# Conformer layer on eight cores: the first two weight units taken tile by tile in four banks, and loaded in halves on ScalarE's DMA queue

## The edit

Unit 1 is taken together with unit 0: each tile of x is multiplied by both units at once, into banks 0 to 3, so `up_first` has four matmuls for each tile instead of two, and the separate passes over banks 2 and 3 are gone. Unit 0 and unit 1 are loaded in halves on ScalarE's queue (first halves of both, then second halves); SyncE's queue begins with the eight tiles of x without weights between them, then unit 2 on. The signals that banks 0 and 1 are done come with the last tile of x.

```diff
-        first_loaded = sem("first_loaded")
+        first_loaded = [sem("first_loaded0"), sem("first_loaded1")]
...
-            load_rows(0)
-            sp.dma_start(w_raw[:, 0, 0:PIECE], a["weights"][0][:, 0:PIECE]).then_inc(first_loaded, 16)
-            load_rows(1)
-            sp.dma_start(w_raw[:, 0, PIECE:UNIT], a["weights"][0][:, PIECE:UNIT]).then_inc(w_loaded[0], 16)
-            for k in range(2, KT):
+            for k in range(KT):
                 load_rows(k)
-            for f in range(1, F_UNITS):
+            for f in range(2, F_UNITS):
...
             def up_first():
 
-                pe.wait_ge(first_loaded, 16)
                 for k in range(KT):
-                    if k == KT // 2:
-                        f_raw_wait(pe, 0)
                     pe.wait_ge(gained_done[k // (KT // 2)], k % (KT // 2) + 1)
-                    for half in range(2):
-                        mm = nc.tensor.matmul(bank(half)[:, 0:HN], w_raw[:, 0, k * P:(k + 1) * P],
+                    for n in range(4):
+                        s, half = DIRECT[n]
+                        if k == 0 and half == 0:
+                            pe.wait_ge(first_loaded[s], 16)
+                        elif k == KT // 2 and half == 0:
+                            f_raw_wait(pe, s)
+                        mm = nc.tensor.matmul(bank(n)[:, 0:HN], w_raw[:, s, k * P:(k + 1) * P],
                                               gained[:, k, half * HN:(half + 1) * HN], start=k == 0, stop=k == KT - 1)
-                mm.then_inc(direct_done, 2)
+                        if k == KT - 1:
+                            mm.then_inc(direct_done, 1)
...
             up_first()
-            for n in range(2, len(DIRECT)):
+            for n in range(4, len(DIRECT)):
                 up_direct(n)
...
             act.dma_start(params[:, gain], a["params"][:, gain]).then_inc(gain_loaded, 16)
+            for s in range(2):
+                act.dma_start(w_raw[:, s, 0:PIECE], a["weights"][s][:, 0:PIECE]).then_inc(first_loaded[s], 16)
+            for s in range(2):
+                act.dma_start(w_raw[:, s, PIECE:UNIT], a["weights"][s][:, PIECE:UNIT]).then_inc(w_loaded[s], 16)
```

## The computation

```python
D_MODEL = 1024; D_FF = 2816; SEQ = 1024

def rms_norm(x, g):
    return x * lax.rsqrt(jnp.mean(x * x, axis=-1, keepdims=True) + EPS) * g

def swiglu_ffn(h, w_up, w_down):
    a, b = jnp.split(h @ w_up, 2, axis=-1)
    return (jax.nn.silu(a) * b) @ w_down

x = x + 0.5 * swiglu_ffn(rms_norm(x, ffn1_norm), ffn1_w_up, ffn1_w_down)
# ... three branches from rms_norm(x, mix_norm), gated, summed, times w_out, added to x
x = x + 0.5 * swiglu_ffn(rms_norm(x, ffn2_norm), ffn2_w_up, ffn2_w_down)
return rms_norm(x, final_norm)
```

## Where the time went without the edit

| | |
|---|---|
| median of 3 runs | 773.6 us (773.15 to 774.09) |
| profiled execution: its own time, its span | 772.43 us, 770.6 us (cores 769.2 to 770.6) |
| PE, DVE, ACT, POOL busy, share of the span | 98%, 84%, 52%, 41% |
| chain that ended last, by engine | PE 75%, DVE 15%, issue 4%, ACT 4%, DMA 1% |
| longest single wait of PE for `x L1716` of DVE, and all three | 2.1 us, 3.0 us |
| PE busy in 46.65 to 200 us | 150.90 of 153.35 us |

### Profiler output for the unedited kernel

How to read it: one execution, slowest core, us unless ns; L and a number is a source line. 1 busy time by engine, 2 the same in 40 slices (tenths; PEclk the granted TensorE clock), 3 DMA queues, 4 the chain that set the end, 5 groups by cost and what they waited for, 6 DMA issues and landing times.

```text
span 770.6 us, 11912 instructions; the slowest of 8 cores (769.2 to 770.6 us)
## 1 busy us (share of the span) xinstructions
PE 751.6 (98%) x4426; PEld 684.8 (89%) x4426; DVE 644.7 (84%) x892; ACT 403.7 (52%) x637; POOL 319.0 (41%) x220
## 2 busy tenths in 40 slices
PE   7999899999999999999999999999999998899996
PEld 5789899999999999999999998999877776688885
DVE  4889779998989898989896689699468889999996
ACT  3543463444443434343434355552356677887885
POOL 0347887968686868686868500100001200000000
PEclk9999999999999999999999999999999999999999
DMA  8257040404040404040403394792049899899991
GB/s 270 89 187 220 4 137 29 146 20 141 24 137 28 138 28 137 28 137 30 137 28 126 88 290 143 251 324 88 27 149 293 290 295 289 265 317 324 324 329 40
DMA packets 41697, 122.29 MB, mean 159 GB/s; under 512 B 3880, under 2 KB 4008, under 8 KB 41384
## 3 DMA queue, kind: packets, MB, share of 16 engines
q1 hardware_dynamic: 38304, 111.95, 45.4%
q10 hardware_dynamic: 3336, 9.59, 3.9%
HBM read 121.00 MB, written 3.15 MB: 161 GB/s over the span
## 4 chain that ended last, share of the span: by engine, by line
PE 75%; DVE 15%; issue 4%; ACT 4%; DMA 1%; POOL 0%; SPq 0%; ACTq 0%; DVEq 0%
PE ps L662 23%; PE ps L664 23%; PE ps L663 23%; DVE w_lo L485 6%; PE ps L848 2%; PE ps L718 2%; ACT w_hi L1135 2%; DMA x<-x_in 1%; DVE x L1716 1%; DVE sums_a L1594 1%; DVE s_lo L543 1%; DVE probs L1862 1%; DVE row_sums L1609 1%; ACT probs L1408 0%; POOL f_lo L549 0%
## 5 line engine op out<-in xcount | busy, mean ns | idle before, releaser
L662 PE MATMUL ps<-s_hi,f_hi 128*128 128x320 f32 x560 | 173.8, 310 | 2.1 <-DVE x L1716 2.1
L663 PE MATMUL ps<-s_lo,f_hi 128*128 128x320 f32 x560 | 173.4, 310 | 0.0
L664 PE MATMUL ps<-s_hi,f_lo 128*128 128x320 f32 x560 | 173.3, 309 | 0.0
L549 POOL TENSOR_TENSOR f_lo<-w_raw,f_hi 128x512 fp32r<-128x512 f32 x84 | 122.6, 1471 | 25.0 <-ACT f_hi L1144 25.0
L662 PE MATMUL ps<-hid_hi,f_hi 128*128 128x320 f32 x352 | 109.5, 311 | 0.3 <-DVE x L1716 0.2
L664 PE MATMUL ps<-hid_hi,f_lo 128*128 128x320 f32 x352 | 108.6, 309 | 0.0
L663 PE MATMUL ps<-hid_lo,f_hi 128*128 128x320 f32 x352 | 108.6, 309 | 0.0
L662 PEld LDWEIGHTS ps<-s_hi,f_hi 128*128 128x128 f32 x560 | 105.7, 189 | 2.5 <-DVE x L1716 2.4
L663 PEld LDWEIGHTS ps<-s_lo,f_hi 128*128 128x128 f32 x560 | 105.7, 189 | 0.1
L664 PEld LDWEIGHTS ps<-s_hi,f_lo 128*128 128x128 f32 x560 | 105.7, 189 | 0.0
L485 DVE TENSOR_TENSOR w_lo<-w_raw,w_hi 128x1024 fp32r<-128x1024 f32 x80 | 97.9, 1245 | 5.2 <-ACT w_hi L1135 3.9
(11 more groups left out here) (224 smaller groups left out, 1546.7 us busy)
## 6 DMA issues: line engine op xcount, KB each, us to landing
w_raw<-weights SPq DMA_DIRECT2D x153, 512.0 KB, 5.7
w_wide<-weights SPq DMA_DIRECT2D x54, 512.0 KB, 7.5
x<-x_in SPq DMA_DIRECT2D x8, 320.0 KB, 8.3
bias_rows<-rel_ext ACTq DMA_DIRECT2D x1, 2560.0 KB
bias<-bias_rows ACTq DMA_DIRECT2D x8, 320.0 KB, 6.3
gates<-b_gate ACTq DMA_DIRECT2D x1, 1536.0 KB, 10.5
mem_tok<-mem_in ACTq DMA_DIRECT2D x1, 1024.0 KB, 5.0
w_raw<-weights SPq DMA_DIRECT2D x2, 256.0 KB, 6.5
```

The lines of the kernel that those rows point to most:

```text
L549: nc.gpsimd.tensor_tensor(f_lo[:, f_slot(p), :], whole_piece(p)[0], f_hi[:, f_slot(p), :].bitcast(F32), ALU.subtract).then_inc(f_lo_done, 1)
L662: nc.tensor.matmul(dst, sh, mh, start=start, stop=False)
L663: nc.tensor.matmul(dst, sh, ml, start=False, stop=False)
L664: return nc.tensor.matmul(dst, sl, mh, start=False, stop=stop)
```

## Timing with the edit

The kernel needs nearly the same time, 0.45% more.

The changed kernel takes 777.44 us (776.03 to 777.72) against 773.66 us before: ratio 1.0045, 95% interval 1.0033 to 1.0058, so it is about 3.5 to 4 us slower. In some runs cores of one die show a lower granted clock and take 10 us longer or more; they are left out of the times here. The profiled execution shows spans of 770.7 to 774.2 us by core, against 769.2 to 770.6 before.

A forecast was written before the change was run, and what follows sets the result against it. VectorE's way to the first factored results, not TensorE, was taken to bound the stretch: at most 2.4 us back less 1.5 for late x leaves 0.9, about 1.0 expected, so 772.6 us, range 771.0 to 774.1.

The forecast's parts named there:

- TensorE alone would gain 2.4 us: First passes while x arrives: four banks (64 records, about 17.6 us) end near 25.2 us instead of 27.6.
- TensorE does not set the end of the stretch: Up to `x L1716` near 88 us: the chain stays mostly on VectorE, ScalarE and GpSimd; an early TensorE only waits longer.
- VectorE's idle 2.4 us can come back: Before the first factored results at 34.90: VectorE idled 0.64 and 1.73 us for totals and factor; at most 2.4 returns.
- x is up to 1.5 us later: Fifth x tile, which begins VectorE's chain: 512 KB of unit 1 compete with x at 333 GB/s, up to 1.5 us later.
- The way to the other side: Rival, loads of x: two queues move less than one, x 3 us later, kernel 774.3 us; slower overall given 0.11.

## Review

### Why the prediction was wrong

The kernel became slower by about 3.8 us (777.44 for 773.66 us), where 1.0 us less was forecast.

**The main cause is the loads: what the first passes need now comes later.** Units 0 and 1, in halves on ScalarE's queue, move beside x on SyncE's, 512 KB more than before in the same time. VectorE multiplied the fifth tile of x by its gain at 14.3 us instead of 12.4, on the mean of the cores, and on four cores the first half of unit 1 landed only at 11 to 12 us. With these loads alone put into the old kernel, TensorE's order untouched, it took 775.66 us for 773.41 (ratio on record 1.0038, 1.0022 to 1.0054). With unit 1 simply put ahead of the third x tile on the one queue, x was 1.6 us later and the kernel 2.0 us slower (ratio 1.0026, 1.0015 to 1.0036). This matches the Trainium skill, page "DMA: Bandwidth & Descriptors", section "Issuing engines are not separate DMA queues": DMAs of all issuing engines interleave on the same 16 DMA engines. In the stretch of 7.26 to 18.82 us the two queues moved 301 to 334 GB/s by core (mean 319), the one queue before 306 to 339 (mean 331).

**The delay takes three ways to the first result of the Strassen part.** In the old kernel, and in the two runs with other loads, TensorE carries it: unit 1's pass of 8.6 us starts after the last tile of x, the row totals follow, and the first result comes 48.3 to 48.4 us after the totals on every core. In the changed kernel unit 1's pass no longer waits for x, but on cores 0, 1, 4 and 7 it waits for its own weights: the chain that ended last starts there with a load of weights, the totals are 2.0 to 2.4 us later than before, and the first result, again 48.3 to 48.4 us after them, is 2.1 to 2.4 us later. On cores 3, 5 and 6 the totals are early, and a collision of VectorE and GpSimd (step 5) makes the first result 3.5 to 5.1 us later. On core 2 the totals are 0.8 us later, x is 3.0 us later, two diagonals collide, and the first result is 3.4 us later. On the mean of the cores it is 3.1 us later, and their spans are 3.2 us longer.

**Step by step:**

1. *TensorE alone would gain 2.4 us: four banks, started near 7.3 us, end near 25.2.* (7.3 us and the 17.6 us reckoned for the four banks make 24.9.) This step failed on half of the cores, since the loads that the passes need were given no price. On cores 3, 5 and 6, which got the weights early, the row totals, which follow the first passes, began at 25.4 to 25.9 us instead of 27.4 to 28.4. On cores 0, 1, 4 and 7 they began at 29.6 to 30.2 us, because unit 1's first half landed at 11 to 12 us, and TensorE, idle for part of the time until then, went on at the 1.2 GHz level for about 5 us: the 60 records left took 17.9 to 18.7 us, where they took 16.4 on a core with the full clock.

2. *TensorE does not set the end of the stretch; VectorE does.* Half right. Before the change TensorE's totals set the first result, by about 0.9 us: VectorE's own way there, from the sum of squares, takes 51.5 to 51.7 us where TensorE does not hold it up (eight cores of two runs with four banks and GpSimd held back, one with the loads of the change, one with all loads on SyncE's queue) and 52.4 in the old kernel. So a TensorE that is early gains at most 0.9 us, and then VectorE does set the end; a TensorE that is late passes on all of its delay.

3. *VectorE's idle 2.4 us can come back.* This step failed: 0.9 us came back. The idle time was not all slack, since GpSimd's splits of the weights ran in most of it. When VectorE's wait was taken away (changed kernel with GpSimd held, a core with TensorE on time), VectorE was 2.54 us better off at 34.5 us and then lost 1.6 of it again, its next pairs of operations taking 3.32 and 2.35 us beside GpSimd's splits instead of 2.75 and 1.28. GpSimd's first two pairs of splits were 1.2 and 1.9 us later there, held until the diagonals were made; what an unheld GpSimd without a collision would leave was not measured.

4. *x is up to 1.5 us later.* Too small: 1.9 us on the mean, 0.5 to 3.0 us by core. So 0.9 less 1.9 is a loss of 1.0 us where all else goes well, and 2.4 less 1.5 had been reckoned as a gain of 0.9. The way to the other side that the prediction named, two queues moving less than one and x 3 us later, ended at 774.3 us: the rate did fall, from 331 to 319 GB/s, x was less late than that, and the kernel was slower still.

5. *What was not priced: who meets whom.* VectorE is later by x and ScalarE and GpSimd are earlier by TensorE, so that VectorE's five diagonals (short operations for the spreading of 1/rms), which used to end at 30.2 us before GpSimd's splits began at 31.0, now start with them at 30.1. All but the last then wait for a whole split: 1.30 us instead of 0.28, 5.2 us for five, TensorE idle for 3.8 us and then at half clock. It hit three of eight cores in full, whose way from the sum of squares to the first result grew from 52.4 us to between 55.1 and 56.1. Brought about by one added wait in the old kernel (it held VectorE by 1.9 us on the core looked at), it made that kernel 0.65% slower. The Trainium skill, page "SBUF — State Buffer", section "Who interferes with whom", says that `tensor_scalar` in a two-port mode and GpSimd lock each other out, and that the other "fully blocks (not throttle)"; the trace agrees, 0.28 us becoming 1.30 beside splits of 1.25 us.

With GpSimd held until the diagonals were made, the collision was gone from every core and the first result came 1.0 us sooner on the mean, but the kernel took 776.97 us (ratio 1.0038): x was still late, and on five cores TensorE was late and set the first result. The metric is the slowest of eight cores, and each of them had its own loss.

**What stays open.** How much of the 3.8 us each effect has in the slowest core can't be summed: the intervals of the change (1.0033 to 1.0058), of the loads alone (1.0022 to 1.0054) and of the change with GpSimd held (1.0024 to 1.0051) overlap. The loads are shown to cost most of it by themselves, but in the old order of passes, where x and not unit 1 carries the delay. Why the same loads give cores 3, 5 and 6 the weights near 9 us and others only at 11 to 12 was not found. Whether four banks would pay with x at its old pace is open too: 0.9 us is the most that the runs with GpSimd held leave room for, and all loads on one queue in another order brought late x tiles on half of the cores, with a time too unsteady to judge.

### What to carry to other kernels

The idle time of VectorE beside a busy GpSimd need not be slack: here 0.9 of 2.5 us was, so ask what GpSimd does in it. Before loads are moved ahead, ask whose first input they delay: 512 KB ahead of x made x 1.6 us later, about what they take to move at 333 GB/s. A pass that is started earlier needs its own weights earlier: on half of the cores the chain started with x before and with these weights after. Part of a change, run alone, can lose the same time by another way, so compare the chains and not only the times. And look at every core: the slowest of eight decides, and cores of one run can lose in different ways.

### What the runs showed of the hardware

- Five short VectorE operations beside four of GpSimd's splits do not wait once but four times, one split each: 273/1298/1367 ns (min/median/max, one core with four banks and all loads on SyncE's queue) where 279 to 289 is their time alone.
- TensorE's clock does not fall alike after like waits. In the kernel before, TensorE on the profiled core waits 2.1 us for VectorE near 87 us and then has a granted clock of 0.92 for 90 to 100 us; in the changed kernel it has the same wait of 2.1 us five us later and keeps 1.00. From the first `x` of the Strassen part to the last before the branches it is 378.6 to 378.8 us or 380.1 to 380.2 us, and the longer time comes on two of eight cores in the kernel before, three in the changed one, five with GpSimd held: about 1.5 us that come and go by core. That is why the profiled core lost 5.1 us early and only 3.6 at the end.
